# A two-layer encoder with routed experts: gathering expert rows by an indirect transfer, and moving the norm weights behind the transposes

### Which function is being tuned?

```python
def rms_norm(x, g):
    y = x * lax.rsqrt(jnp.mean(x * x, axis=-1, keepdims=True) + EPS)
    return y * g

def swiglu(x, w_gate, w_up, w_down):
    return (silu(x @ w_gate) * (x @ w_up)) @ w_down

h = x
h = h + concat(neighbourhood(u, ...), memory(u, ...)) @ even_w_out      # u = rms_norm(h, even_norm1)
h = h + swiglu(rms_norm(h, even_norm2), even_w_gate, even_w_up, even_w_down)
h = h + concat(gla(u, ...), memory(u, ...)) @ odd_w_out                 # u = rms_norm(h, odd_norm1)
h = h + experts(rms_norm(h, odd_norm2), router, odd_w_gate, odd_w_up, odd_w_down)   # 2 of 8 per token
return rms_norm(h, final_norm)
```

### Which lines change?

Expert rows. At the expert norm, GpSimd multiplies the normed tokens by the norm's weights where they lie (`xn_gained`) and stores them to a buffer in DRAM, `xn_rows`. In each unit, `pick` for the next unit is built one block earlier (c == 4); at c == 5 PE multiplies it by the token numbers (a table `token`), two matmuls of one column, which gives for each place the row it takes; DVE copies that to `row_of` (unsigned integers), and GpSimd issues one indirect transfer of 128 rows of 4 KB into `gx_rows`. PE then turns those rows (`turn_rows`, eight transposes a half) where `gather` stood; splitting them stays as it was. Unit 0 still gathers by matmuls.

Last gated block. `turn_hidden(NC - 1)` goes between the two halves of `down(NC - 2)`. Accordingly ACT and DVE split that block ahead of cutting slot 41, not behind it.

Norms. Norms 0 to 4 apply only the inverse root to the tokens; ACT does it for token group 0 (for both at norm 1), DVE for group 1 (for both at norm 0). The norm's weights are applied behind the transposes, where a feature is a partition: as a scale in ACT's copy and as the scalar in DVE's subtraction, each in two instructions of 256 columns in place of one of 512. The columns `gain_of` for this come from one transposed load of all five weights at the start; the broadcasts of weights 0 to 3 go. The EPS addition moves from GpSimd to DVE (`add_eps`). Behind norm 2, ACT's cut of the second feed-forward slot moves behind the turned pairs. The broadcast of weight 4 waits for the gated silu (`sgn_ready`) and stands ahead of the first expert loads on SP's queue; it uses the buffer that `g_norm` had till then. The final norm keeps its form.

The diff, cut to its core (declarations, semaphores and calls of the same kind at the other norms are left out):

```diff
             def next_gain(i):
-                if i >= 2:
-                    sp.wait_ge(xn_ready, 4 * i)
                 sp.dma_start(gain[:], gains[i:i + 1, :].partition_broadcast(P)).then_inc(gain_in, 16)
 
             sp.dma_start(mem_sb, mem.rearrange("(t p) d -> p t d", p=P)).then_inc(mem_in, 16)
             sp.dma_start(cst[:, 0:EARLY], tables[:, 0:EARLY]).then_inc(early_in, 16)
-            next_gain(0)
+            sp.dma_start(gain_rows, gains[0:5, :].rearrange("g (k p) -> (g k) p", p=P)).then_inc(gains_in, 16)
             put(0, mem_kv.rearrange(kp, p=P)[:, 0:4, :])
             sp.dma_start(h[:], x.rearrange("(t p) d -> p t d", p=P)).then_inc(x_in, 16)
-            sp.dma_start(gain_x, gains[1:2, :].partition_broadcast(P)).then_inc(gain_x_in, 16)
             put(1, mem_kv.rearrange(kp, p=P)[:, 4:8, :])
...
+            sp.wait_ge(sgn_ready, 1)
+            next_gain(4)
...
             def turned_high(i):
                 for b in range(4):
                     act.wait_ge(turned, 4 * i + b + 1)
-                    act.activation((memT_hi if i == 0 else xt_hi)[:, 2 * b:2 * b + 2, :],
-                                   ps[:, b, :].rearrange("p (k t) -> p k t", k=2),
-                                   ACT.Copy).then_inc(xt_hi_ready, 1)
+                    for k in (2 * b, 2 * b + 1):
+                        ins = act.activation((memT_hi if i == 0 else xt_hi)[:, k, :],
+                                             ps[:, b, T * (k % 2):T * (k % 2 + 1)], ACT.Copy,
+                                             scale=gain_of[:, KD * i + k:KD * i + k + 1])
+                    ins.then_inc(xt_hi_ready, 1)
+
+            def norm(i, src, tokens):
+
+                for t in tokens:
+                    k = TT * i + t
+                    act.wait_ge(rstd_ready, k + 1)
+                    for n in range(2):
+                        cols = slice(512 * n, 512 * (n + 1))
+                        act.activation(xn[:, t, cols], src[:, t, cols], ACT.Copy,
+                                       scale=rstd[:, k:k + 1]).then_inc(xn_ready[t], 1)
...
+            norm(1, h, range(TT))
...
+                norm(i, h, range(1))
+                turned_high(i)
                 if i == 2:
                     high_to(S_FF + 1)
-                turned_high(i)
...
-                high_unit(UNIT_SLOTS - 1)
+                high_unit(UNIT_SLOTS - 2)
                 hT_high(NC - 1)
                 high_unit(moe_slot("down", NC - 2, 1) + CUT)
                 gather_high(u + 1, 0)
...
+            pool.wait_ge(gain_in, 16)
+            pool.wait_ge(turned, 20)
+            for t in range(TT):
+                pool.wait_ge(xn_ready[t], 10)
+                for n in range(2):
+                    cols = slice(512 * n, 512 * (n + 1))
+                    pool.tensor_tensor(xn[:, t, cols], xn[:, t, cols], gain[:, cols], ALU.mult).then_inc(xn_gained, 1)
+            for t in range(TT):
+                pool.wait_ge(xn_gained, 2 * (t + 1))
+                nc.gpsimd.dma_start(xn_rows[P * t:P * (t + 1), :], xn[:, t, :]).then_inc(rows_kept, 16)
+            nc.gpsimd.memset(mhalf[:, 4:5], 0.0).then_inc(pool_turn, 1)
+            pool.wait_ge(units_ready, 1)
+            n_more = pool.value_load(unit_i[0:1, 0:1], min_val=0, max_val=3)
+            with pool.Fori(0, n_more + E) as u:
+                pool.wait_ge(rows_known, u + 1)
+                pool.tensor_tensor(mhalf[:, 4:5], mhalf[:, 0:1], mhalf[:, 1:2], ALU.add).then_inc(pool_turn, 1)
+                pool.wait_ge(rows_kept, 16 * TT)
+                nc.gpsimd.indirect_dma_start(gx_rows, None, xn_rows[:, :],
+                                             bass.IndirectOffsetOnAxis(ap=row_of[:, 0:1], axis=0)
+                                             ).then_inc(rows_in, 16)
+            inverse_root(5)
...
+            def add_eps(i, pieces, tokens=range(TT)):
+
+                for t in tokens:
+                    k = TT * i + t
+                    dve.wait_ge(sumsq_ready, 4 * i + pieces.index((t, 1)) + 1)
+                    dve.tensor_scalar(ss[:, k, 0:1], ss[:, k, 0:1], ss[:, k, 1:2], EPS, ALU.add,
+                                      ALU.add).then_inc(eps_added, 1)
+
+            def norm(i, src, tokens):
+
+                for t in tokens:
+                    k = TT * i + t
+                    dve.wait_ge(rstd_ready, k + 1)
+                    for n in range(2):
+                        cols = slice(512 * n, 512 * (n + 1))
+                        dve.tensor_scalar(xn[:, t, cols], src[:, t, cols], rstd[:, k:k + 1], None, ALU.mult
+                                          ).then_inc(xn_ready[t], 1)
...
             def turned_low(i):
                 for b in range(4):
                     dve.wait_ge(xt_hi_ready, 4 * i + b + 1)
                     hi, lo = (memT_hi, memT_lo) if i == 0 else (xt_hi, xt_lo)
-                    dve.tensor_tensor(lo[:, 2 * b:2 * b + 2, :],
-                                      ps[:, b, :].rearrange("p (k t) -> p k t", k=2),
-                                      hi[:, 2 * b:2 * b + 2, :].bitcast(F32),
-                                      ALU.subtract).then_inc(xt_lo_ready, 1)
+                    for k in (2 * b, 2 * b + 1):
+                        ins = dve.scalar_tensor_tensor(lo[:, k, :], ps[:, b, T * (k % 2):T * (k % 2 + 1)],
+                                                       gain_of[:, KD * i + k:KD * i + k + 1], hi[:, k, :].bitcast(F32),
+                                                       ALU.mult, ALU.subtract)
+                    ins.then_inc(xt_lo_ready, 1)
...
+            add_eps(2, BY_HALF)
+            norm(2, h, range(1, TT))
...
-                    if c == 5:
+                    if c == 4:
                         dve.wait_ge(pick_turned, u + 1)
                         build_picks(u + 1)
-                low_unit(UNIT_SLOTS - 1)
+                    if c == 5:
+                        dve.wait_ge(rows_counted, u + 1)
+                        dve.wait_ge(pool_turn, u + 1)
+                        dve.tensor_copy(row_of[:], ps[:, 7, 2 * P:2 * P + 1]).then_inc(rows_known, 1)
                 hT_low(NC - 1)
...
+            pe.wait_ge(xn_gained, 2 * TT)
...
-                def down(i):
+                def down(i, between=None):
                     pe.wait_ge(hT_lo_ready, u * NC + (i + 1))
                     for half in range(2):
+                        if half == 1 and between is not None:
+                            between()
                         w = cut_slot(moe_slot("down", i, half), 2)
...
+                def turn_rows(u, b):
+                    pe.wait_ge(rows_in, u * 16 + 16)
+                    for k in range(4 * b, 4 * b + 4):
+                        ins = pe.transpose(ps[:, 2 + b, P * (k % 4):P * (k % 4 + 1)], gx_rows[:, P * k:P * (k + 1)],
+                                           ident)
+                    ins.then_inc(gathered, 1)
...
-                    if c >= 1:
+                    if c == NC - 1:
+                        down(NC - 2, between=lambda: turn_hidden(NC - 1))
+                    elif c >= 1:
                         down(c - 1)
                     if c == 3:
                         for t in range(TT):
                             ins = pe.transpose(ps[:, 7, P * t:P * (t + 1)], pick[:, t, :], ident)
                         ins.then_inc(pick_turned, 1)
-                turn_hidden(NC - 1)
-                gather(u + 1, 0)
+                    if c == 5:
+                        pe.wait_ge(pick_ready, u * 2 + 4)
+                        for t in range(TT):
+                            ins = pe.matmul(ps[:, 7, 2 * P:2 * P + 1], pick[:, t, :], const("token")[:, t:t + 1],
+                                            start=(t == 0), stop=(t == 1))
+                        ins.then_inc(rows_counted, 1)
+                turn_rows(u, 0)
                 down(NC - 1)
-                gather(u + 1, 1)
+                turn_rows(u, 1)
```

More of the change, by code:

```diff
@@ L23 @@
 I32 = mybir.dt.int32
+U32 = mybir.dt.uint32
 AX_X = mybir.AxisListType.X
@@ L153, in shape_constants @@
     put("iota", np.broadcast_to(np.arange(P), (P, P)))
+    put("token", np.arange(P)[:, None] + P * np.arange(TT)[None, :])
     x, dc = np.arange(SHIFT_W)[None, :], np.arange(RPB_C)[:, None]
@@ L197, in build @@
         rstd = sb("rstd", [P, 6 * TT])
+        gain_of = sb("gain_of", [P, 5 * KD])
         mhalf = sb("mhalf", [P, 8])
         stat = sb("stat", [P, 20, 2, 3])
-        gnb = sb("gnb", [P, DV])
+        gnb = gain[:, 0:DV]
         pickT = sb("pickT", [P, TT, P], F32R)
@@ L342, in build @@
         half_ready, zT_ones, at_zeroed = sem("half_ready"), sem("zT_ones"), sem("at_zeroed")
-        sumsq_ready, eps_added, rstd_ready, xn_ready = (
-            sem("sumsq_ready"), sem("eps_added"), sem("rstd_ready"), sem("xn_ready"))
+        sumsq_ready, eps_added, rstd_ready, gains_turned, gains_ready, xn_gained = (
```

(40 more changed lines are left out.)

42 lines of the change are left out of this document (21 added, 21 removed).

### What did one profiled run look like?

The page is one execution under the profiler, slowest core; times in us unless marked ns, Lnnn a source line. Parts: engine busy times, 40 slices in busy tenths (PEclk is TensorE's granted clock), DMA queues, the critical chain, the costliest instruction groups (busy, mean ns, idle before and its releaser), DMA issues.

```text
span 1503.3 us, 20846 instructions
## 1 busy us (share of the span) xinstructions
PE 1457.3 (97%) x7832; PEld 1240.3 (83%) x7832; DVE 1170.6 (78%) x986; ACT 978.4 (65%) x904; POOL 21.4 (1%) x41
## 2 busy tenths in 40 slices
PE   6999999999998899999999999999999999999997
PEld 6986999998966788888888888888888888888885
DVE  5667544544774798898888888888888888898887
ACT  5455444334833677777777777777777777777775
POOL 1000000000010000000000000000000000000000
PEclk9999999999998999999999999999999999999999
DMA  9534555535535599899999989989989998998982
GB/s 320 192 115 137 186 194 183 181 115 162 161 113 196 183 387 369 317 376 376 324 344 385 376 302 383 374 310 372 378 308 369 383 365 312 375 369 319 372 323 90
DMA packets 198192, 428.42 MB, mean 285 GB/s; under 512 B 8805, under 2 KB 39041, under 8 KB 198146
## 3 DMA queue, kind: packets, MB, share of 16 engines
q1 hardware_dynamic: 198146, 427.79, 79.3%
HBM read 426.71 MB, written 1.05 MB: 285 GB/s over the span
## 4 chain that ended last, share of the span: by engine, by line
PE 88%; DVE 5%; ACT 3%; issue 2%; DMA 1%; POOL 0%; SPq 0%; DVEq 0%; POOLq 0%; ACTq 0%
PE ps L1358 27%; PE ps L1360 27%; PE ps L1359 27%; PE ps L1867 1%; DVE w_lo L1306 1%; PE ps L1836 1%; ACT w_hi L767 1%; PE ps L1911 1%; DVE w_lo L871 1%; ACT w_hi L505 1%; DMA raw<-mem_kv 1%; PE ps L1482 0%; PE ps L1804 0%; PE ps L1446 0%; PE ps L1379 0%
## 5 line engine op out<-in xcount | busy, mean ns | idle before, releaser
L1306 DVE TENSOR_TENSOR w_lo<-raw,w_hi 128x2048 fp32r<-128x2048 f32 (+1 forms) x224 | 442.4, 1984 | 61.5 <-ACT w_hi L767 60.7
L767 ACT ACTIVATE w_hi<-raw 128x2048 fp32r<-128x2048 f32 (+1 forms) x224 | 372.7, 1672 | 130.3 <-PE ps L1360 130.2
L1358 PE MATMUL ps<-w_hi,xt_hi 128*128 128x512 f32 (+2 forms) x1048 | 408.1, 389 | 3.0 <-DVE xt_lo L1193 1.5
L1360 PE MATMUL ps<-w_hi,xt_lo 128*128 128x512 f32 (+2 forms) x1048 | 400.9, 383 | 0.0
L1359 PE MATMUL ps<-w_lo,xt_hi 128*128 128x512 f32 (+2 forms) x1048 | 400.2, 382 | 0.0
L1306 DVE TENSOR_TENSOR w_lo<-arena,w_hi 128x2048 fp32r<-128x2048 f32 x144 | 295.6, 2053 | 29.8 <-ACT w_hi L767 29.1
L767 ACT ACTIVATE w_hi<-arena 128x2048 fp32r<-128x2048 f32 x144 | 248.6, 1727 | 82.6 <-PE ps L1360 82.3
L871 DVE TENSOR_TENSOR w_lo<-raw,w_hi 128x2048 fp32r<-128x2048 f32 (+2 forms) x69 | 149.5, 2170 | 124.2 <-ACT w_hi L505 124.1
L1358 PEld LDWEIGHTS ps<-w_hi,xt_hi 128*128 128x128 f32 x1048 | 197.3, 188 | 42.8 <-DVE w_lo L1306 3.3
L1360 PEld LDWEIGHTS ps<-w_hi,xt_lo 128*128 128x128 f32 x1048 | 197.4, 188 | 37.9
L1359 PEld LDWEIGHTS ps<-w_lo,xt_hi 128*128 128x128 f32 x1048 | 197.7, 189 | 34.7
(11 more groups left out here) (228 smaller groups left out, 1205.5 us busy)
## 6 DMA issues: line engine op xcount, KB each, us to landing
raw<-exp_gate SPq DMA_DIRECT2D x74, 1024.0 KB, 5.5
raw<-exp_up SPq DMA_DIRECT2D x48, 1024.0 KB, 5.6
arena<-exp_down SPq DMA_DIRECT2D x48, 1024.0 KB, 5.3
arena<-exp_up SPq DMA_DIRECT2D x40, 1024.0 KB, 7.0
raw<-exp_down SPq DMA_DIRECT2D x40, 1024.0 KB, 6.5
arena<-exp_gate SPq DMA_DIRECT2D x24, 1024.0 KB, 6.7
raw<-exp_up SPq DMA_DIRECT2D x32, 512.0 KB, 4.9
raw<-even_gate SPq DMA_DIRECT2D x11, 1024.0 KB, 5.4
```

The source lines that it names most:

```text
L767: ins = act.activation(w_hi[:, n % CUT, at:at + src.shape[1]], src, ACT.Copy)
L1306: ins = dve.tensor_tensor(w_lo[:, n % CUT, cols], src, w_hi[:, n % CUT, cols].bitcast(F32), ALU.subtract)
L1358: pe.matmul(dst, a[0], b[0], start=start, stop=False, skip_group_check=shared)
L1360: return pe.matmul(dst, a[1], b[0], start=False, stop=stop, skip_group_check=shared)
```

### How fast was the old version?

| what | value |
|---|---|
| median of 3 runs | 1506.14 us (1502.95 to 1506.96) |
| the profiled execution | 1505.14 us, span 1503.3 us |
| busy share of the span | PE 97%, PEld 83%, DVE 78%, ACT 65%, POOL 1% |
| largest DMA queue | q1, 427.79 MB, 79.3% of 16 engines' span |
| DMA rate over the span | 285 GB/s |
| chain that ended last | PE 88%, DVE 5%, ACT 3%, issue 2%, DMA 1% |

### Faster or slower?

The kernel now needs 1.2% more time.

The changed kernel takes 1523.46 us (median of 4 runs, 1522.33 to 1524.61), the kernel before 1504.64 in the same session: a ratio of **1.0118**, 95% interval [1.0104, 1.0132]. It is slower, by 18.8 us. The forecast was 1526, within 1508 to 1542.

What follows compares the result with a forecast made beforehand. PE's order of work in the eight expert units was taken as the bound. 1505.1 us + 10.1 (units) + 12 (lowered clock) - 2 (norms and start) = 1525.2, as a median 1526, range 1508 to 1542.

Steps and rivals of the forecast that it cites:

- The forecast case: Expert units: PE waits before the earlier turn and its clock falls behind it; 1518 to 1542 us, chance 0.53.
- (c): Turn inside "down 5": PE waits for DVE's gated product of block 6, +2.45 us a unit.
- The clock: Behind the turn's wait: PE at half clock, 1.7 us in seven units of eight, +12 us (0 to +27).
- the rival: Turn inside "down 5": the wait comes but the clock stays full; 1514.2 us, chance 0.27.
- (a): Row gathers in a unit: two of 16 matmuls become two sets of eight transposes, -1.82 us a unit.
- (b): Start of slot 40: its wait for the gated block's split goes, as the block turns earlier, -0.39 us a unit.
- (d): Counting the rows on PE: two one-column matmuls, +0.22 us a unit.
- (e): DVE behind its block 5 product: waiting for the count delays the cut of slot 35, +0.1 us a unit.
- (f): Next unit's start: DVE's row of work makes PE wait before slot 2, +0.8 us in seven units of eight.
- rows late: Row transfer: GpSimd's steps sit out DVE's cuts and PE waits behind slot 39; 1550 us at 22 us, chance 0.05.
- The norms: Norms and start of the kernel: shorter paths and fewer weight broadcasts, together -2 us (-9 to +4).
- the units' own terms: Eight expert units without the lowered clock: 8 x 0.56 + 7 x 0.8 = +10.1 us.

Runs made afterwards that it cites:

- e2: Changed kernel with DVE's gated product of block 6 moved ahead of its cut of slot 40: 1491.89 us, ratio 0.9912.
- e3: Changed kernel with ten matmuls that nobody reads put ahead of the turn inside "down 5", where PE waits: 1509.84 us, ratio 1.0030.
- e4: Kernel before with only the earlier turn of the last gated block, gathers and norms as before: 1526.46 us, ratio 1.0142.
- e6: e2 with both halves of the rows also turned and split ahead of "down 6": 1489.18 us, ratio 0.9896.
- e5: Kernel before with only the norms' part of the change: 1504.41 us, ratio 0.9989.
- e1: Changed kernel with the turn put back behind both halves of "down 5", rows and norms as changed: 1505.88 us, ratio 1.0005.

### Why was the prediction right, and where its terms were not?

The forecast case came: the wait ahead of the turn, with the lowered clock behind it, and e2 and e3 show both by taking them away. The sum came within 2.5 us, and that closeness is in part luck: some of its terms missed in opposite directions, and the number of units in which the clock falls was a guess.

- **(c), the wait: +2.45 forecast, +2.37 measured.** It was read from the order of DVE's queue in the earlier trace rows, and e2, which changes that order alone, removes it.
- **The clock: 12 us forecast, 12.4 measured (e3).** The 1.7 a unit came out as 1.55, and it fell in eight units, not seven. e4 shows how near the rival was: the same wait left the clock up in five units of eight. That this kernel pays eight times could not be read from the trace of before; with e4's three falls the clock would have cost 3 x 1.55 = 4.7 us (an estimate), and the time, near 1516, would have lain where the prediction put its rival.
- **(a) and (b): -2.21 forecast together, -2.79 measured.** The step that is wrong here is "two sets of eight transposes". The description of the change says eight a half too; that is wrong. The loop of `turn_rows` runs over four feature blocks, so a half is four transposes. The groups of the changed kernel by line:

```profile
L1958 PE MATMUL ps<-cst,arena 128*128 128x128 f32 x64 | 9.6, 272 | 0.0
...
L1985 PE MATMUL ps<-cst,arena 128*128 128x1 f32 x32 | 4.0, 229 | 0.0
```

  The first row has 64 transposes in eight units, two halves each: four a half. By the 0.11 us of one, the turn would save 2 x (1.78 - 0.43) = 2.70, not 1.82; part of it comes back as the wait before the scatter, which the second gather had covered and which the prediction did not see.
- **(d), the counts: +0.22 forecast, +0.49 measured.** The second row shows four passes a unit where the text counts two matmuls; they take 0.36 us on PE, and 0.13 go to the switch behind them: the next slot takes 2.85 us instead of 2.72.
- **A second switch, in no term: about +0.12.** The first slot behind a set of transposes is longer too: slot 39, now behind the turn, takes 2.84 us in e2, where the clock doesn't fall, against 2.72 before. Slot 40 paid for such a switch already (2.85 before, 2.83 after).
- **(e), DVE's wait for the count: +0.1 forecast, none measured.** No slot behind it starts late.
- **(f), DVE's row at the next unit's start: +0.8 forecast, +0.75 measured**, with e6 as the test that it is that row. In the last unit, where no slot follows, the same lateness moves the sums into h and so the end. It was counted for seven units, and it is paid in eight.
- **The rows in time.** GpSimd's timeline in the first unit of the changed kernel:

```profile
594.60 2.20 POOL L884 TENSOR_TENSOR mhalf<-mhalf 128x1 f32<-128x1 f32 x1 [109.54 <-DVE row_of L1397]
596.97 1.82 POOL L886 DMA_INDIRECT arena<-xn_rows,row_of  x1 [0.17 <-issue]
```

  What the trace has for those two lines over the whole run (durations in ns as lowest, median, highest):

```profile
L884 POOL TENSOR_TENSOR mhalf<-mhalf x8: 2198/2202/2204, 594.6 to 1479.8; 128x1 f32<-128x1 f32 x8
...
DMA to landing us min/median/max: 6.9/8.5/8.9
```

  The one-column operation takes 2.20 us in all eight units, while DVE's cut of 2.29 us from 594.46 runs beside it; the earlier trace rows had 0.30 for such a step undisturbed. The transfer is issued at 596.97 and lands 8.5 us later by the median, near 605.5; PE asks at 615.59. Some 10 us of the cover are left, so the rival "rows late" was far off. The Trainium skill, "SBUF — State Buffer", section "SBUF: two separate sides", says that GpSimd and a DVE instruction with two SBUF inputs take their shared ports in turn, each for a whole instruction; the trace agrees, with that 2.20 beside the 2.29, and it costs nothing here, as nobody waits for GpSimd.
- **The norms: -2 forecast, 1.6 in e5 (0.3 to 3.2), 1.9 ahead of the units in the profile.** Right in size as far as that interval goes, but the reasons are not confirmed. The scalings are near the 0.68 us assumed (0.606 on DVE, 0.713 on ACT); the split in halves is dearer than assumed. And the prediction's own working gives -0.3 a norm, with a later last pair; the -0.4 that it then takes has no reason. Further groups of the changed kernel by line:

```profile
L952 DVE SCALAR_TENSOR_TENSOR xt_lo<-ps,gain_of,xt_hi 128x256 fp32r<-128x256 f32 x32 | 12.9, 476 | 4.1 <-ACT xt_hi L531 4.1
...
L531 ACT ACTIVATE xt_hi<-ps,gain_of 128x256 fp32r<-128x256 f32 x32 | 12.1, 490 | 4.3 <-PE ps L1445 4.3
...
L543 ACT ACTIVATE xn<-h,rstd 128x512 f32<-128x512 f32 x10 | 6.6, 713 | 1.3 <-POOL rstd L847 1.1
...
L935 DVE TENSOR_SCALAR xn<-h,rstd 128x512 f32<-128x512 f32 x6 | 3.4, 606 | 2.0 <-POOL rstd L847 2.0
```

  Instructions in a row overlap at their ends (eight on ACT from 149.69 take 3.02 us, not 8 x 0.490), so the busy time of a group, and not the mean of one, says what a pair costs. On DVE that is 12.9 / 16 = 0.81 us, against 9.9 / 16 = 0.62 in the earlier trace rows: 0.19 more, where 0.16 was assumed. On ACT it is 12.1 / 16 = 0.76 against 8.2 / 16 = 0.51: 0.24 more, where 0.16 was assumed. Nor are the 1.9 us ahead of the units clear of the spread of single profiles. The first slot of the first unit starts between 496.66 and 500.07 in the six kernels with the new norms (mean 498.0), and between 499.29 and 500.29 in the three with the old ones (mean 499.9). Part of this is the clock: behind the second norm it stood at 0.50 in two of the six (e1, e3) and in all of the three. What part of the gain is the clock and what the shorter path, no run separates.

So the units' own terms, forecast at +10.1, make about +7.2: the span's +17.4, plus the 1.9 gained ahead of the units and 0.3 in the final norm (the 0.7 us behind the last matmul are +1.0 of (f) in the last unit and -0.3 of the norm), less the clock's 12.4. Against the forecast the rows gain 8 x 0.58 = 4.6 us more, the counts cost 8 x 0.27 = 2.2 more, the second switch costs 8 x 0.12 = 1.0, and (e) is not there.

### What carries over to other kernels?

Moving a consumer earlier on one engine is only half an edit: look up when its producer, in its own fixed order, has the result, and move that too; here one product ahead of one cut turned +18.8 us into -13.5. Cheaper work on the bounding engine can be worth nothing where the old work covered somebody's latency (e1), so list what each removed instruction was covering. Where a wait recurs in a loop, price the clock behind it apart from the wait, by filling the wait with matmuls that nobody reads.

### What was not expected of the hardware?

- A wait of the same length and at the same place in the loop lowered PE's clock to 0.50 in eight units of eight in the changed kernel and in three of eight in e4, in one profiled execution of each. A wait of 1.58 us (e1) left it at 1.00 in all eight. Why the clock falls behind the longer wait in some units only was not tried.
- The indirect transfer of 512 KB took 6.9 to 8.9 us from issue to landing, where SP's load of the same size took 5.6, and 1.77 us of GpSimd's time. SP's 512 KB loads of expert weights in the same kernel took 3.9 to 5.5 us (medians of the forms of that size).
